# Gate of both experts, then up of both, two weight pieces at a time

### What does this kernel compute?

```python
a = jnp.einsum('nd,edf->enf', t, w_gate)      # w_gate, w_up: (16, 2048, 512)
b = jnp.einsum('nd,edf->enf', t, w_up)
hid = jax.nn.silu(a) * b * combine.T.astype(t.dtype)[:, :, None]
y = jnp.einsum('enf,efd->nd', hid, w_down)    # w_down: (16, 512, 2048)
```

### What was edited?

The four pieces of a group are no longer waited for together: the matmuls of the two gate pieces come first, with their own waits and releases, and then those of the two up pieces. The number of matmuls, their shapes and the order in which pieces are released stay.

```diff
-                        held = [ring8[chunk_wait(m, 4 * c + j)] for j in range(4)]
-                        for k in range(4):
-                            kt = 4 * c + k
-                            done = []
-                            for j in range(4):
-                                h = j % 2
-                                done.append(mm(bank[j // 2][CAP * h:CAP * h + CAP, :], xg[:, kt, slots[h]], held[j][:, k, :],
-                                               start=kt == 0, stop=kt == KT - 1, tile_position=(0, CAP * h)))
-                        for last in done:
-                            last.then_inc(moe_used, 1)
+                        for b in range(2):
+                            held = [ring8[chunk_wait(m, 4 * c + 2 * b + h)] for h in range(2)]
+                            for k in range(4):
+                                kt = 4 * c + k
+                                done = [mm(bank[b][CAP * h:CAP * h + CAP, :], xg[:, kt, slots[h]], held[h][:, k, :],
+                                           start=kt == 0, stop=kt == KT - 1, tile_position=(0, CAP * h)) for h in range(2)]
+                            for last in done:
+                                last.then_inc(moe_used, 1)
```

### What did one profiled run look like?

The page is one execution under the profiler, slowest core; times in us unless marked ns, Lnnn a source line. Parts: engine busy times, 40 slices in busy tenths (PEclk is TensorE's granted clock), DMA queues, the critical chain, the costliest instruction groups (busy, mean ns, idle before and its releaser), DMA issues.

```text
span 1615.9 us, 26050 instructions
## 1 busy us (share of the span) xinstructions
PE 1515.1 (94%) x10284; PEld 1183.4 (73%) x10284; DVE 573.7 (36%) x840; ACT 472.6 (29%) x586; POOL 238.1 (15%) x398
## 2 busy tenths in 40 slices
PE   6779999999999999999999999998999989989985
PEld 3259999999989899898998989995444444444442
DVE  2134444433543334333343335545031222222224
ACT  2223333334343434434344334433101101101102
POOL 0006677810510000000000001221000000000002
PEclk9779999999999999999999999998999999999997
DMA  9994445443177675676756767426999999999991
GB/s 379 421 391 171 163 168 181 159 166 122 43 295 291 265 293 233 239 292 265 291 236 237 292 264 286 167 79 261 380 422 421 421 421 422 422 422 422 422 418 63
DMA packets 63116, 456.67 MB, mean 283 GB/s; under 512 B 7728, under 2 KB 8112, under 8 KB 9440
## 3 DMA queue, kind: packets, MB, share of 16 engines
q1 hardware_dynamic: 62352, 454.66, 70.5%
q0 software_dynamic: 720, 1.41, 0.3%
HBM read 452.93 MB, written 3.12 MB: 282 GB/s over the span
## 4 chain that ended last, share of the span: by engine, by line
PE 80%; DMA 13%; DVE 2%; issue 1%; ACT 1%; SPq 1%; DVEq 0%; ACTq 0%
PE bank_g L1235 14%; PE bank_g L1237 14%; PE bank_g L1236 14%; PE bank_g L1503 10%; DMA ring<-in_w_up 9%; DMA ring<-in_w_ada 5%; PE bank_y L1235 4%; PE bank_y L1535 4%; PE bank_y L1236 4%; PE bank_y L1237 4%; PE bank_y L1206 4%; PE bank_g L1454 1%; PE bank_y L1215 1%; PE bank_g L1455 1%; DVE x L1093 1%
## 5 line engine op out<-in xcount | busy, mean ns | idle before, releaser
L813 DVE TENSOR_TENSOR wl<-mixw,wh 128x1024 fp32r<-128x1024 f32 x224 | 285.1, 1276 | 444.4 <-ACT wh L622 438.0
L1235 PE MATMUL bank_g<-hh,wh 128*128 128x288 f32 x1280 | 382.4, 299 | 6.7 <-DVE wl L813 6.7
L1236 PE MATMUL bank_g<-hl,wh 128*128 128x288 f32 x1280 | 378.7, 296 | 0.0
L1237 PE MATMUL bank_g<-hh,wl 128*128 128x288 f32 x1280 | 377.3, 295 | 0.0
L622 ACT ACTIVATE wh<-mixw 128x1024 fp32r<-128x1024 f32 x224 | 236.6, 1058 | 299.2 <-PE bank_g L1237 185.2
L1235 PEld LDWEIGHTS bank_g<-hh,wh 128*128 128x128 f32 x1280 | 240.9, 188 | 20.4 <-issue 13.4
L1503 PE MATMUL bank_g<-ring,xg 128*64 128x512 f32 x1024 | 226.8, 594 | 24.9 <-DMA ring<-in_w_up 18.3
L1237 PEld LDWEIGHTS bank_g<-hh,wl 128*128 128x128 f32 x1280 | 242.0, 189 | 0.0
L1236 PEld LDWEIGHTS bank_g<-hl,wh 128*128 128x128 f32 x1280 | 241.3, 189 | 0.1
L1503 PEld LDWEIGHTS bank_g<-ring,xg 128*64 128x64 f32 x1024 | 82.5, 137 | 150.1 <-issue 148.1
L1535 PE MATMUL bank_y<-dring,hidT 128*64 128x512 f32 x512 | 111.6, 593 | 10.0 <-DVE x L813 9.2
(11 more groups left out here) (284 smaller groups left out, 2105.6 us busy)
## 6 DMA issues: line engine op xcount, KB each, us to landing
adaw<-in_w_ada SPq DMA_DIRECT2D x64, 1024.0 KB, 6.4
ring<-in_w_gate SPq DMA_DIRECT2D x64, 1024.0 KB, 15.8
ring<-in_w_up SPq DMA_DIRECT2D x64, 1024.0 KB, 18.6
dring<-in_w_down SPq DMA_DIRECT2D x64, 1024.0 KB, 17.8
mixw<-in_w_mix SPq DMA_DIRECT2D x48, 1024.0 KB, 5.0
mixw<-in_w_gt SPq DMA_DIRECT2D x48, 1024.0 KB, 8.5
ring<-in_w_ada SPq DMA_DIRECT2D x32, 1024.0 KB, 17.7
brw<-in_w_br SPq DMA_DIRECT2D x16, 1536.0 KB, 9.5
```

Of the source, the lines that this page charges most:

```text
L813: return dve.tensor_tensor(out, a, b, op)
L1235: mm(out, wh[:, s, k, :], hi[:, first + k, :], start=start and k == 0, stop=False)
L1236: mm(out, wh[:, s, k, :], lo[:, first + k, :], start=False, stop=False)
L1237: last = mm(out, wl[:, s, k, :], hi[:, first + k, :], start=False, stop=stop and k == HALF - 1)
```

### What were the times without the change?

| what | value |
|---|---|
| median of 3 runs | 1618.02 us |
| profiled execution, its own time | 1617.67 us |
| its span | 1615.9 us |
| TensorE matmuls busy | 1515.1 us (94%) |
| VectorE, ScalarE, GpSimd busy | 573.7, 472.6, 238.1 us |
| HBM read | 452.93 MB |
| gate and up matmuls (L1503) | 1024 records, 226.8 us, 594 ns each |
| down matmuls (L1535) | 512 records, 111.6 us, 593 ns each |
| idle of TensorE before L1503, for up pieces | 18.3 us in 13 waits |

### What did the forecast say?

The prediction took weight transfers at 422 GB/s to bound the mixture stage, with gains only at its two ends: 1618.0 - 3.2 (start) - 3.5 (end) = 1611.3 us, range 1609.0 to 1615.0.

### Faster or slower?

About level: a run takes 0.23% less time than it did.

| | before | after |
|---|---|---|
| median of 20 runs each | 1619.2 us | 1615.72 us |
| lowest to highest | 1616.88 to 1625.4 | 1612.94 to 1620.62 |
| profiled execution, its own time | 1617.67 us | 1620.62 us |
| its span | 1615.9 us | 1618.9 us |

The ratio after to before is 0.9977, with a 95% interval of 0.9968 to 0.9985: 2.4 to 5.2 us less, by the median 3.5 us. The forecast was 1611.3 us, 6.7 us less.

The account below looks back on a forecast made before the run.

Parts of the forecast that it names:

- What bounds the stage: Mixture stage: weight transfers set the pace at 422 GB/s, 9.9 us per group of four pieces against TensorE's 7.09 us.
- The start, -3.2 us: Mixture's first groups: gate pieces come free 3.5 us earlier, moving the whole transfer stream forward by nearly that; -3.2 us.
- The 0.3 us: Deducted from the earlier freeing for a gap before the first down pieces come free, which a backlog covered before.
- The end, -3.5 us: Stage's last group: gate half done before the up pieces land, only 3.5 us left of 7.09 us; -3.5 us.
- The strongest way to slower: Sixteen matmul records accumulating into one bank lose overlap: group 10.5 us, not 7.09, time about 1635 us; slower given 0.04.

### Why was the prediction wrong?

The measured gain is 3.5 us (1619.2 to 1615.72 us, ratio 0.9977, 0.9968 to 0.9985) where 6.7 us were forecast. The main cause of what was gained is the wait for two pieces instead of four at the last group of the stage. From the landing of the last up piece to the end of the last down product it was 26.0 us in all three executions that waited for four there, and 23.6 to 23.7 us in all five that waited for two: 2.4 us. With the new waits but all four pieces freed at the end of the group, the last down product ended 466.2 us after the mixture's first matmul instead of 467.7, although its transfers came 0.8 us later; with the new freeing but the old wait for four it ended at 467.6; with both, at 465.4 and 465.2 in two executions.

**What bounds the stage: right.** The forecast said that transfers set the pace at 422 GB/s and that the order inside a group costs TensorE nothing. The stage still moves 421 to 422 GB/s and a group of 32 matmul records still takes 7.09 us.

**The start, -3.2 us: the step that failed.** The forecast said that the gate pieces would come free 3.5 us earlier after the first group, and that the whole stream of transfers would move by nearly that and arrive so at the end. Three things were mis-sized or wrong:

- The first refill was asked for 2.6 us earlier, not 3.5 (3.65 instead of 6.22 us after the mixture's first matmul). In the old order the four signals sit on the last four of the 16 matmuls and not all at the end, so the first already came after the 13th; now it comes after the 7th. Six matmuls of 0.443 us are 2.66 us. The later up pieces did not come free earlier (7.08 us in both).
- The 0.3 us that I took off for the gap ahead of the first down pieces were too little. From 48 to 56 us the transfers ran at 358 GB/s where they had run at 423 GB/s, which is 0.5 MB or 1.2 us. (In three other executions with the early freeing it was 366 to 380 GB/s, 0.8 to 1.1 us.)
- What was left did not reach the wait. A piece has landed when the slowest of its 16 parts has. In four executions with the early freeing the median part of the last up piece landed at 439.2 us on average, against 441.3 us in three without it, but the last part at 441.7 against 442.3 us. I had forecast by the sum of bytes, as if the 16 engines were one pipe.

With the new order in the first pair alone, the down product ended at 467.9 us, as before. On average of those traces the start was worth 0.6 us at the last landing, not 3.2, and that is within their scatter. The timed runs say less: this kernel measured 1618.41 us beside 1619.81 (ratio 0.9989, 0.9977 to 1.0001), so they leave the start anything from nothing to 3.7 us. Taken with the 2.4 us of the end, the 5.2 us at most of the whole change leave it 2.8 us at most, if the two parts add up.

**The end, -3.5 us: right in its mechanism, too large in what was left.** The forecast was that the gate half of the last group would be done when the up pieces land. It was: the down product started 3.33 us earlier (450.40 instead of 453.73 us). But I also said that the last transfer would keep ahead of it. I took its end before the change from the share of a slice (1575.8 us, which is 460.2 us after the mixture's first matmul), while its last part landed at 461.5; and I took off a head start that did not arrive, as it landed at 461.6 in the changed kernel. So the last quarter of the down product waited 0.82 us, and 2.3 us of the 3.3 were left at its end (2.4 when counted from the landing of the last up piece). The remaining work after it took 33.2 us instead of 32.5 in the profiled executions. Most of that is in the last six matmuls, and there the clock differs. Before, then after (stretch, us, busy time and records of each engine, granted clock, DMA share, GB/s):

```profile
1602.95:1604.30 1.35, 1.33 (x6) 1.02 (x6) 0.00 (x0) 0.00 (x0) 0.00 (x0) 0.69 0.00 0
```

```profile
1605.42:1607.22 1.80, 1.79 (x6) 1.43 (x6) 0.00 (x0) 0.00 (x0) 0.00 (x0) 0.50 0.00 0
```

At a granted clock of 0.50, the lower of its two levels, they take 1.80 us; where part of them still ran at the upper level (0.69 on average) they take 1.35. The order of the matmuls is not the reason. The kernel that waits for four and frees two has the new order and took 1.33 us for them (clock 0.70) and 32.45 us in all; the one with the new order in the first pair alone has the old order in all pairs behind it and took 1.80 us (clock 0.51).

**The strongest way to slower**, that sixteen records in a row into one bank would stretch a group to 10.5 us, did not come: 7.09 us. (The 10.5 us came from no row.) Something like it came when, in the first pair, four matmuls of one half of the array were put in a row: 8.94 us for a group, and 1620.77 us for the kernel (ratio 1.0012, 0.9998 to 1.0027).

**What stays open.** From the mixture's first matmul on, the traces give 2.0 us (500.4 us to the end of the span on average of the three that keep the old wait at the last group, 498.4 of the two with the whole change), the timed runs 2.4 to 5.2 us. The stages ahead of the mixture, which the change doesn't touch, end anywhere between 1113.95 and 1120.31 us in eight traces, so that a single execution can't settle the rest. The timed parts can't either: new waits alone (freeing 0.9 us later than before) gave 0.9988 (0.9973 to 1.0003), new freeing alone 0.9986 (0.9973 to 0.9999), which is as much, and by its time the freeing may be worth more than its one trace shows. That the end outweighs the start is read from the traces and not from the times. Why the slowest part loses what the others keep is not shown, only seen (below).

### What carries over to other kernels?

Where the transfers are the limit, split a wait at the very last use of them: what TensorE can do before the last piece lands is gained once per kernel, here 2 to 3 us, and nothing in the middle. A head start given to a queue is not a gain until the slowest of the 16 parts of a piece has it; look at when a piece's wait ends at the far end of the stage, not at the bytes moved. When one execution of each kernel is compared, count a gain from the event that it hangs on (here the landing of the last up piece) and not from the stage's start: that took out a scatter of 0.8 us. And look where a semaphore is raised in the old code, matmul by matmul, before pricing an earlier release.

### What did the runs show of the hardware?

The 16 parts of a piece drift apart, and while the queue stays full they hardly come together again (by at most 0.4 us in 350 us, in eight traces). In the trace of the changed kernel, the parts of a piece were 0.8 us apart 28 us after the mixture's first matmul, 3.3 us at the first piece of the second pair, and 3.8 to 3.9 us from 59 us on until the end 400 us later. The last part falls back in steps. In the changed kernel run once more, the last parts of two pieces in succession landed 77.27 and 81.29 us after the mixture's first matmul, 4.02 us apart where 2.48 is the rule, and the lateness stayed to the end. Between the two, at 78.98 us, the trace lists a 16 KB transfer of the instruction queue, 1.09 us long. All seven traces in which the first group took 7.09 us have one at 78.8 to 79.1 us, and from one piece to the next there the lead that early freeing gives the last part falls from 1.2 to 0.4 us on average. In the first trace of the changed kernel, though, the last parts kept their 2.47 us there; it had made its own step of 4.02 us earlier (55.14 to 59.16 us), with such a transfer at 55.43 us. That these transfers are what delays the parts is argued from the times, not shown.

Two halves of the array in turn took 7.09 us for 32 records of 512 columns, in two orders of the banks; the same records with one half four matmuls in a row took 8.94 us, at a granted clock of 1.00 in both. Where the records of that order did not start in pairs, they started 0.43 to 0.45 us apart, and the pairs about 0.43 us apart as well: in these records the second half of the array costs next to no time beside the first.
